# Another order for the last eight gathered rows before the gate of an encoder trunk

**Profile.** The page is one execution under the profiler, slowest core; times in us unless marked ns, Lnnn a source line. Parts: engine busy times, 40 slices in busy tenths (PEclk is TensorE's granted clock), DMA queues, the critical chain, the costliest instruction groups (busy, mean ns, idle before and its releaser), DMA issues.

```text
span 1834.4 us, 16304 instructions
## 1 busy us (share of the span) xinstructions
PE 1563.4 (85%) x5481; PEld 919.9 (50%) x5484; DVE 1099.8 (60%) x1551; ACT 406.3 (22%) x590; POOL 856.3 (47%) x1089
## 2 busy tenths in 40 slices
PE   8999999999888988987777867777777777877997
PEld 8998888889534544542222323222222233323486
DVE  6677546557675564645556565655556565554765
ACT  4445455331101011010101101010110101111254
POOL 0000000002766876766666756666666666575500
PEclk9999999999998999999999999999999999999999
DMA  7445545859999999999999999999999999999962
GB/s 259 161 161 162 183 138 185 310 193 348 412 421 422 422 417 421 412 419 420 421 422 421 420 422 422 421 422 422 421 422 423 421 422 421 422 419 422 396 207 86
DMA packets 132075, 648.42 MB, mean 353 GB/s; under 512 B 14318, under 2 KB 14938, under 8 KB 65962
## 3 DMA queue, kind: packets, MB, share of 16 engines
q0 software_dynamic: 74640, 542.41, 71.4%
q1 hardware_dynamic: 57170, 105.10, 16.9%
q10 hardware_dynamic: 200, 0.06, 0.0%
HBM read 645.43 MB, written 2.10 MB: 353 GB/s over the span
## 4 chain that ended last, share of the span: by engine, by line
POOL 32%; issue 24%; PE 24%; DMA 16%; DVE 3%; ACT 0%; POOLq 0%; DVEq 0%; SPq 0%; ACTq 0%
PE acc L1684 12%; DMA v_ring<-in_peer_v_dram,idxv 11%; POOL v_ring L505 9%; POOL u_ring L498 9%; POOL tick L504 8%; PE acc L1730 4%; DMA u_ring<-in_peer_u_dram,idxu 4%; POOL tick L497 3%; PE acc L2044 2%; PE mix L1684 2%; POOL v_ring L517 1%; DVE u_ring L1405 1%; PE mix L2044 1%; PE mix L1797 1%; POOL u_ring L511 1%
## 5 line engine op out<-in xcount | busy, mean ns | idle before, releaser
L1405 DVE CUSTOM_DVE_ANT_0 u_ring<-u_ring,xn 128x2048 f32<-128x2048 f32 x252 | 577.5, 2292 | 450.8 <-DMA u_ring<-in_peer_u_dram,idxu 449.1
L2044 PE MATMUL mix<-v_ring,diag 128*128 128x512 f32 x1024 | 486.5, 621 | 119.5 <-DMA v_ring<-in_peer_v_dram,idxv 102.5
L2044 PE MATMUL acc<-v_ring,diag 128*128 128x512 f32 x960 | 440.6, 603 | 134.9 <-DMA v_ring<-in_peer_v_dram,idxv 131.6
L2044 PEld LDWEIGHTS mix<-v_ring,diag 128*128 128x128 f32 x1024 | 194.9, 197 | 378.1 <-issue 269.2
L2044 PEld LDWEIGHTS acc<-v_ring,diag 128*128 128x128 f32 x960 | 174.1, 190 | 398.7 <-issue 224.9
L504 POOL TENSOR_TENSOR tick<-tick 128x1 f32<-128x1 f32 x224 | 193.0, 861 | 281.3 <-PE acc L2044 151.8
L842 ACT ACTIVATE diag<-ident,wgt 128x128 f32<-128x128 f32 x224 | 86.0, 398 | 759.3 <-PE acc L2044 380.8
L498 POOL DMA_INDIRECT u_ring<-in_peer_u_dram,idxu x224 | 230.2, 1027 | 35.3 <-issue 29.8
L505 POOL DMA_INDIRECT v_ring<-in_peer_v_dram,idxv x224 | 229.2, 1023 | 35.2 <-issue 8.8
L1001 DVE TENSOR_TENSOR w_lo<-raw,w_hi 128x2048 fp32r<-128x2048 f32 x64 | 146.6, 2292 | 126.9 <-ACT w_hi L617 125.6
L617 ACT ACTIVATE w_hi<-raw 128x2048 fp32r<-128x2048 f32 x63 | 120.6, 1915 | 197.5 <-PE acc L1684 94.6
(11 more groups left out here) (366 smaller groups left out, 1675.3 us busy)
## 6 DMA issues: line engine op xcount, KB each, us to landing
raw<-in_w_in_dram SPq DMA_DIRECT2D x48, 1024.0 KB, 5.1
raw<-in_w_out_dram SPq DMA_DIRECT2D x16, 1024.0 KB, 5.4
raw<-in_w_ple_gate_dram SPq DMA_DIRECT2D x16, 1024.0 KB, 5.5
qw_u<-in_peer_query_dram SPq DMA_DIRECT2D x4, 1024.0 KB, 15.1
raw<-in_peer_query_dram SPq DMA_DIRECT2D x4, 1024.0 KB, 5.1
qw_v<-in_peer_query_dram SPq DMA_DIRECT2D x4, 1024.0 KB, 9.1
u_ring<-in_peer_u_dram,idxu POOLq DMA_INDIRECT x256, 16.0
v_ring<-in_peer_v_dram,idxv POOLq DMA_INDIRECT x248, 14.9
```

The lines of the kernel that those rows point to most:

```text
L1405: V.tensor_tensor_reduce(out=u_ring[:, k % DEEP, :], in0=u_ring[:, k % DEEP, :], in1=xn2[:, b, :], scale=1.0, scalar=0.0, op0=ALU.mult, op ...
L2044: ins = T.matmul(pairs[j // 2][:, (j % 2) * CW:(j % 2 + 1) * CW], diag[:, k % DEEP, :], v_ring[:, k % DEEP, j * CW:(j + 1) * CW], start=Fa ...
```

**Timings so far.**

| | before |
|---|---|
| time, median of 3 runs | 1836.8 us (1836.35 to 1836.88) |
| profiled execution | 1836.17 us, its span 1834.4 us |
| TensorE matmuls busy | 1563.4 us (85%) |
| VectorE busy | 1099.8 us (60%) |
| GpSimd busy | 856.3 us (47%) |
| ScalarE busy | 406.3 us (22%) |
| DMA over the span | 648.42 MB, 353 GB/s |
| DMA from 1684 to 1760 us of the span | 26.62 MB, 350 GB/s |

**Reference program.**

```python
D_MODEL, SEQ, PEER_HEADS, PEER_TOPK, PEER_BLOCK = 2048, 256, 8, 16, 128

def peer_ffn(xn, w_query, sub_keys, expert_u, expert_v):
    ...
    def block(xb):                                   # 128 tokens
        ...
        idx = jnp.take_along_axis(cidx, pos, axis=-1)  # 8 heads x 16 rows for each token
        g = jax.nn.softmax(top_s, axis=-1)
        a = jax.nn.gelu(jnp.einsum('thkd,td->thk', expert_u[idx], xb).astype(jnp.float32))
        return jnp.einsum('thk,thkd->td', (g * a).astype(xb.dtype), expert_v[idx])
...
        h = h + peer_ffn(rmsnorm(h, norm_ffn[i]), ...)
        gate = jax.nn.sigmoid(rmsnorm(h, norm_ple[i]) @ w_ple_gate[i])
        h = h + gate * (p[i] @ w_ple[i])
    return rmsnorm(h, norm_final)
```

**Patch.** Two places change. In the list of gathers, the last eight were, with v for TensorE's rows and u for VectorE's: v4 u4 v5 v6 u5 v7 u6 u7. They become v4 u4 u5 v5 u6 v6 v7 u7. And the sync engine, which held the second half of the gate's first chunk until u6 had landed, holds it until v7 has. In both versions this is the last gather but one.

```diff
         last_rows = [(False, 0), (False, 1), (True, 0), (True, 1), (False, 2), (True, 2), (True, 3), (False, 3),
-                     (True, 4), (False, 4), (True, 5), (True, 6), (False, 5), (True, 7), (False, 6), (False, 7)]
+                     (True, 4), (False, 4), (False, 5), (True, 5), (False, 6), (True, 6), (True, 7), (False, 7)]
...
                     if q == NQ // 2:
-                        sp.wait_ge(u_in[6 % DEEP], 16 * ((TOPK // DEEP) * G + len(dve_picks) // DEEP))
+                        sp.wait_ge(v_in[7 % DEEP], 16 * ((TOPK // DEEP) * (G - 1) + len(pe_picks) // DEEP))
```

**Effect.** The kernel needs nearly the same time, 0.21% more.

The changed kernel took 1840.26 us (median of 8 runs, 1839.37 to 1843.52), the kernel before 1836.57 us in the same comparison (8 runs, 1834.62 to 1838.29). The ratio is 1.0021, with a 95% interval of 1.0012 to 1.003: slower by 3.7 us, with 2.2 to 5.5 us possible. The profiled execution took 1840.48 us.

A forecast was written before the change was run, and what follows sets the result against it. The prediction took the gathers, about 2.6 us each, to set the pace; TensorE's row 7 starting 3.5 us later, less 0.47 us of idle, gave about +3.0 us and 1839.8 us, range 1837.8 to 1841.6.

The forecast's parts named there:

- the 0.2%: Whole kernel: the loss of about +3.0 us, 0.16%, stays inside 0.2%; chance within 0.65, slower by more 0.32.
- The landing times: TensorE's last rows: row 5 lands at about 1722.9, row 6 at about 1728.1, row 7 at about 1730.7 us.
- The last gather: VectorE's row 7, last in both orders: its 1733.72 us should stand, and VectorE's final additions with it.
- +3.0 us: TensorE's transposes: row 7 starts 3.5 us later; less 0.47 us of idle, 3.0 us reach the end, 0.16%.
- The 0.47 us: TensorE before the transposes at 1736.39: its idle wait for VectorE, taken off row 7's 3.5 us delay.
- The rival: GpSimd issues the last two gathers late, both rows 7 land 1.7 us later: 1841.5 us; slower by over 0.2%: 0.32.

**Why the forecast held, and where it was short.**

**The cause.** The change gave TensorE's last rows later places among the gathers, and TensorE has 4.2 us of gate slices queued between its last row and the transposes that VectorE waits for. In the trace VectorE's scaling of the transposed columns waited 3.13 us for these transposes, and from the start of TensorE's row 4 to the end of the span the kernel took 121.53 us instead of 119.03, 2.50 us more. With the 18 products of these slices put behind the transposes, and TensorE kept from idling by products of zeros, the same stretch was 120.14 us in the new order and 119.38 us in the old: the order's cost fell from 2.50 to 0.76 us, and the medians of these two kernels lay 0.6 us apart. So the late rows in front of these slices are the main cause of the 2.50 us in the profiled execution; what is left, 0.76 us, came by a second path, told below.

**The number.** The forecast was 1839.8 us, and 1840.26 us was measured. The ratio of 1.0021 lies just over the 0.2% that the forecast expected the loss to stay under, and its interval, 1.0012 to 1.003, has both sides of that bound. That the two times are so close is partly luck, since the trace accounts for 2.50 us of the measured 3.7.

**The landing times held in the profiled execution.** The forecast took a gather to be 2.6 us and so put TensorE's row 5 at 1722.9 and row 6 at 1728.1 us. On the scale of the kernel before (times of the changed kernel less the 1.80 us by which its row 4 was late), row 5 started at 1722.81 and row 6 at 1728.15. Row 7 was already there when row 6 ended, as forecast: two rows in 7.11 us. The near hit of row 5 is partly luck: it started 7.44 us after row 4 here, and 7.63, 8.17, 8.21 and 8.34 us after it in the four other traces with the same order of gathers up to row 5.

**The last gather was no later, as forecast.** VectorE's row 7 started at 1733.21 on that scale, against 1733.72. The earlier gathers of VectorE's rows 5 and 6 gained nothing, because row 7 still ends the sequence.

**+3.0 us was 2.50, because one wait was missed.** The transposes came 2.86 us later (23.88 us after row 4 instead of 21.02), near the forecast of 3.0. But VectorE's scaling behind them had slack of its own: before, the transposes ended at 1737.48 and the scaling began only at 1737.83, behind VectorE's second half row. This 0.35 us comes off, and from there on the delay is 2.5 us to the end; the slices behind took 33.05 and 44.10 us, as before. The two rows of the kernel before:

```profile
1736.42 1.28 DVE L1552 SCALAR_TENSOR_TENSOR h<-u_ring,wgt,h 128x1024 f32<-128x1024 f32 x1
...
1737.83 1.23 DVE L984 TENSOR_TENSOR tfp_gate<-acc,par 128x1024 f32<-128x1024 f32 x1
```

The 0.47 us for which TensorE had idled before these transposes, which the forecast also took off, belongs to one execution: VectorE's row 7 started 18.35 us after TensorE's row 4 there, and 18.17 and 17.79 us after it in the two other traces with the old order.

**The rival didn't come about.** It was that GpSimd, held up by VectorE's additions that now run back to back, would issue the last two gathers so late that they land 1.7 us later. GpSimd did issue them 1.55 us later: the last but one at 1722.85 on the scale of before, against 1721.30, and the last at 1724.18 against 1722.63. The issue of the last one, before and after, each on its own scale:

```profile
1722.63 0.95 POOL L587 DMA_INDIRECT u_ring<-in_peer_v_dram,idxv  x1 [0.15 <-issue]
```

```profile
1725.98 0.95 POOL L587 DMA_INDIRECT u_ring<-in_peer_v_dram,idxv  x1 [0.15 <-issue]
```

Both were issued well ahead of the landing of TensorE's row 6, which stands in front of them and was taken up at 1728.15 on the scale of before, and the last one was used 0.5 us earlier than before. Late issue cost nothing here. The weights' load cost nothing either: the sync engine issued the half that it holds back at 1730.72 on that scale, against 1730.50 before, and the chain that ended last does not pass through it.

**What the forecast didn't see: a second path and the clock.** When TensorE's row 5 ends, ScalarE and then VectorE split a weight slice, and VectorE does so ahead of its rows 6 and 7. So VectorE's row 6 ran no earlier in the changed kernel (1730.67 us on the scale of before, against 1730.51), and this path was within 0.20 us of setting its row 7. With the slices out of the way it did set it, 0.79 us later than in the old order, where this row's gather also came 0.56 us earlier than in the kernel before: that is the 0.76 us. And in these traces TensorE paid for longer waits for its rows: with VectorE's sixth row alone put ahead, TensorE idled 3.14 us, the clock fell to half, and three rows took 12.23 us instead of some 10.55; with only VectorE's seventh row and TensorE's eighth exchanged it idled 3.24 us, and one row took 5.08 us instead of 3.67. Each half of the change cost more in its trace (3.04 and 3.45 us) than the whole (2.50 us), whose idle times of 2.38 and 1.67 us left the clock at 1.00.

**What stays open.** The measured difference is 3.7 us, with 2.2 to 5.5 us possible, and the trace accounts for 2.50. The other 1.2 us may be chance. Two dips of the clock that cost about 1.5 us each were seen in some traces: the one before row 5, and one at 100 us, ahead of all that was changed, which was in the profiled execution of the change and not in that of before. How often either comes in the timed runs was not measured. The profiled execution of the change had the earliest row 5 of the five traces with this order up to there. In two others, where the row started 8.17 and 8.21 us after row 4 and nothing filled the wait, the clock fell; so other executions of the changed kernel may lose more than 2.50 us, which is not shown. With the idle time before row 5 filled by products of zeros the changed kernel took 1839.01 us, 2.2 us over the kernel before, but its interval of 1.1 to 4.4 us doesn't set it apart from the change.

**What to carry to other kernels.**

When two engines share one stream of transfers, moving one engine's pieces forward moves the other's back: look for each engine not at when its last piece lands, but at what is queued behind that piece and who waits for it. Here the last transfer of all belonged to VectorE in both orders, so TensorE's earlier rows had been free, and giving them up cost as much as TensorE's later rows took, less the slack that both engines had. To compare two traces, read from an event just ahead of the change to the end; a difference that is there already at that event belongs to something else.

**What the runs showed of the hardware.**

TensorE's clock, around the rows of the change: in four traces, after 3.10, 3.14, 3.24 and 3.90 us without work, the granted clock stood at half, 1.2 GHz of 2.4, in part of the work that followed, and the rows or slices there took 1.4 to 1.7 us longer. After 2.38 us in the changed kernel it stayed at full. A window of the kernel with the new order and the first gate slices moved behind the transposes, in which TensorE had just idled 3.10 us:

```profile
1725.80:1729.20 3.40, 3.02 (x4) 1.50 (x5) 0.00 (x0) 0.00 (x0) 2.31 (x4) 0.50 0.89 333
```

The Trainium skill, in "TensorE: Matmul & The Clock Gate", section "Part 1: The HAM clock gate (the "warmup" mystery)", names two states, 1.2 GHz for an idle and 2.4 GHz for a busy TensorE. The traces agree: 0.50 in this window, 1.00 in the next one, from 1729.20 to 1733.00 us. With ten products of zeros in the idle time the clock stood at 1.00 around the rows in all three kernels that had them; in two of these it had fallen without them.

The length of the idle time alone doesn't settle it. Some 100 us ahead of the change TensorE idled 3.20 us in every trace; the clock then stayed at full in four of them and fell in five. First the kernel before, then the one with VectorE's sixth row alone put ahead:

```profile
1623.83 3.70 PE L2044 MATMUL acc<-v_ring,diag 128*128 128x512 f32 x8 [3.20 <-ACT diag L842]
```

```profile
1624.00:1629.00 5.00, 4.08 (x10) 1.61 (x11) 2.30 (x2) 1.06 (x4) 4.63 (x6) 1.00 1.00 411
```

```profile
1623.79 8.40 PE L2044 MATMUL acc<-v_ring,diag 128*128 128x512 f32 x15 [3.20 <-ACT diag L842]
```

```profile
1624.00:1629.00 5.00, 5.00 (x8) 2.01 (x8) 2.30 (x2) 0.61 (x3) 4.64 (x6) 0.66 1.01 416
```

And in the kernel before it fell after a wait of only 2.26 us, before 1468.35 us: 0.62 in the window from 1468.5 to 1473 us.

The gathers were used in the order of their issue, most of them about 2.6 us apart (VectorE's last one in the kernel before 3.2 us after the one ahead of it), but the same gather came up to 0.9 us later in one execution than in another: row 5 of TensorE started 7.44 us after row 4 in the changed kernel, and 8.34 us after it in the kernel with the slices moved and the idle time filled.
